# Prompt attention: P is turned and scaled in one f32 product with a diagonal of the reciprocal sums; one key staging buffer

## The chip, the cores and the metric

The kernel runs on one core of one Trainium2 chip. The metric is the device time of one execution, in microseconds (us); smaller is better. The kernel before takes 1644.46 us, the median of three runs (1641.55 to 1647.09).

## The reference, cut to what matters

One layer of a hybrid decoder is computed for a prompt of 1024 tokens and for 32 sample tokens: attention, an mLSTM and an HGRN2 side by side, an output projection, then a squared-ReLU MLP. The change lies in the attention of the prompt: 8 heads of 64, three dilated windows whose softmaxes are mixed by their own sums. The kernel folds the three into one softmax over all causal keys, with a bias that holds the relative bias and the logarithm of how many of the windows hold the key:

```
s = q @ k.T * 64 ** -0.5 + bias
m = max(s);  p = exp(s - m);  l = sum(p)
o = (p / l) @ v
```

The keys themselves are an output too (p_attn_k, s_attn_k), one row per token.

## The kernel before, in words

The program has seven phases, a to g; each of the first four ends in a barrier over all engines, and so do the last ones. Prompt attention is phase c. It is written out for each engine by hand, and the engines meet by semaphores alone.

The work is cut into 32 pairs p = (hp, i): four pairs of heads hp, and in each the eight query tiles i of 128 tokens, smallest first (line 1471). Pair i has i + 1 key tiles for each of its two heads h2, so its P has 2(i+1) blocks of 128x128. A group is up to four blocks of one head that share one PSUM bank (line 1475): two groups in a pair with i below 4, four groups in the others. Two banks, 4 and 5, take the groups in turn.

For one pair the steps are these.

- TensorE, `scores` (line 1543): q times k for both heads, into banks 0 to 3; it waits until the pair before has left these banks.
- VectorE, `biases` (line 1645): adds the bias, keeps the negated scores in one of six buffers PB, and their minimum in `negm`.
- ScalarE, `exponents` (line 1610): the exponential in place in PB, with the sums in `psum_of_exp`.
- VectorE, `scales` (lines 1652 and 1653): the reciprocal of the sums, then PB times the reciprocal, over all (i+1) x 128 columns.
- TensorE, the turning (line 1564): each block of PB is transposed with the identity as the other operand; a group waits until the group two before it has been copied (`taken_through`).
- ScalarE (line 1617) copies all groups but the last of a pair out of PSUM, VectorE (line 1601) the last one, both in `copy_groups` (line 1594).
- TensorE, the value product (line 1583): v times the turned P, for both heads; then ScalarE copies the output to `mixa` (line 1621).

The order on TensorE in turn p is: turning of p, scores of p + 3, value product of p. On VectorE: the copy of p's last group, biases of p + 3, scales of p + 2. On ScalarE: the copies of p, exponents of p + 2, the copy of the output of p.

After pair 3i + 2 TensorE transposes the keys of tile i (line 1590) into the bank that the output of the pair before has left; ScalarE copies them to one of two staging buffers (line 1627), and SP stores that to the output (line 1500). SP's queue has, between these stores, the loads of the biases of the coming head pairs (lines 1508 and 1491), which wait until biases have been used up, and loads of the sample's cache.

In turn 3 VectorE prepares the operand of the sample's key biases (line 1663), which waits for constants and `rel_bias` from memory; in turn 4 TensorE multiplies it (line 1574) and VectorE adds the mask (line 1673).

Line 1444, which the prediction uses for a price, is in phase b: for the sample's HGRN states it issues 2 x 8 f32 products of a stationary 32x128 and a moving 32x128 operand.

Of the kernel before, what the change touches and what calls it, by code (L numbers as in the profile page):

```python
# [39 lines left out]
P = 128  # L40
# [106 lines left out]
def program(nc, i_, o_):  # L147

    ctx = ExitStack()
    with ctx:  # L150
# [3 lines left out]
        def sem(name):  # L154
            return ctx.enter_context(nc.semaphore(name))
# [44 lines left out]

        R_aqk = place("R_aqk", 32768, 8448)
        R_va = place("R_va", 41216, NTILE * 512)
        R_kstage = place("R_kstage", 11264, 1024)
        R_att = place("R_att", 0, 6144)
        R_mixa = place("R_mixa", 12800, 4096)
        R_cache = [place(f"R_cache{n}", at, 3584) for n, at in enumerate(
# [391 lines left out]
                                                           sem("scan_done"), sem("gated"))  # L598
        aqk_in, va_in = sem("aqk_in"), sem("va_in")
        gate_stored = sem("gate_stored")  # L600
        k_psum, k_taken, k_stored = sem("k_psum"), sem("k_taken"), [sem(f"k_stored{n}") for n in range(2)]
        kstage = [R_kstage[:, n * 512:(n + 1) * 512] for n in range(2)]
        aqk_far = nc.dram_tensor("queries_and_keys", [8, P, NTOK], F32, kind="Internal").ap()

        def three(ap):
# [8 lines left out]
        def by_token(what, i):  # L614
            if i < NCH:
                return o_["p_" + what][0, 0, i * P:(i + 1) * P]
            return o_["s_" + what][0].rearrange("b t h e -> (b t) h e")
# [841 lines left out]
        PB = [R_att[:, n * S:(n + 1) * S] for n in range(2, 6)] + [R_pb3, R_pb4]  # L1459
        G = [R_att[:, n * S:(n + 1) * S] for n in range(2)]  # L1460
        GS = [R_gside[:, n * 256:(n + 1) * 256] for n in range(2)]
        PT = [view(R_pt, n * S, k=NCH, q=P) for n in range(2)]
        g_in, gside_in = sem("g_in"), sem("gside_in")
        s_psum, biased, exped = sem("s_psum"), sem("biased"), sem("exped")
# [32 lines left out]
        def phase_c_sync(sp):  # L1497
            def keys_out(i):
                sp.wait_ge(k_taken, i + 1)
                sp.dma_start(by_token("k", i), kstage[i % 2][0:rows(i), :].rearrange("p (h e) -> p h e", e=E))\  # L1500
                  .then_inc(k_stored[i % 2], 16)

            def bias_in(hp):
                if hp:
                    sp.wait_ge(biased, 2 * NCH * hp)
                for h2 in range(2):
                    src = bass.AP(frep.tensor, (2 * hp + h2) * P * FW + P - 1, [[FW - 1, P], [1, S]])
                    sp.dma_start(G[h2], src).then_inc(g_in, 16)

            bias_in(0)  # L1510
            bias_side_in(sp, 1)
            load_caches(sp, (0, 1, 2))
            sp.dma_start(keyrows, const("c_bias_keys")).then_inc(e_in, 16)
            sp.dma_start(keymask, const("c_key_mask")).then_inc(e_in, 16)
            sp.dma_start(bother, const("c_other_batch")).then_inc(e_in, 16)
            for t in range(NT):
                sp.dma_start(ra[32 * t:32 * t + 32, :], i_["rel_bias"]).then_inc(e_in, 16)
            load_caches(sp, (4,))
            for i in range(NTILE):
                keys_out(i)  # L1520
                if i in (2, 5):
                    bias_side_in(sp, i // 3 + 2)
                if i == 2:
                    sp.wait_ge(bkey_ready, 2)
                    load_caches(sp, (3,))
                if i in (1, 3, 5):
                    bias_in(i // 2 + 1)
            sp.wait_ge(k_stored[0], 16 * 5)
            sp.wait_ge(k_stored[1], 16 * 4)

        KEY_BIAS_AT = 4
        KEYS_AT = {3 * i + 2: i for i in range(NTILE)}
# [1 line left out]
        def phase_c_pe(pe):  # L1534
            def scores(p):
                hp, i = PAIRS[p]
                if p:
                    pe.wait_ge(biased, 2 * p)
                nk = (i + 1) * P
                for c in range(0, nk, 512):  # L1540
                    for h2 in range(2):
                        part = slice(64 * h2, 64 * h2 + 64)
                        mm = pe.matmul(PS[:, 2 * h2 + c // 512, 0:min(512, nk - c)],  # L1543
                                       aqk[part, hp, i * P:(i + 1) * P], aqk[part, 4 + hp, c:min(c + 512, nk)],
                                       start=True, stop=True)
                        if c + 512 >= nk:
                            mm.then_inc(s_psum, 1)

            pe.wait_ge(aqk_in, 16 * 8)
            pe.wait_ge(va_in, 16 * NTILE)  # L1550
            for p in range(3):
                scores(p)
            for p in range(NP):
                hp, i = PAIRS[p]
                if p == KEY_BIAS_AT + 1:
                    pe.wait_ge(bkey_ready, 2)
                for j, (h2, k0, k1) in enumerate(groups[p]):
                    gid = gsum[p] + j
                    if k0 == 0:
                        pe.wait_ge(p_scaled, 2 * p + h2 + 1)  # L1560
                    if gid >= 2:
                        taken_through(pe, gid - 1)
                    for k in range(k0, k1):
                        t = pe.transpose(PS[:, 4 + gid % 2, (k - k0) * P:(k - k0 + 1) * P],  # L1564
                                         PB[(2 * p + h2) % 6][:, k * P:(k + 1) * P], ident[:, :])
                    t.then_inc(pT_psum, 1)
                if p + 3 < NP:
                    scores(p + 3)
                taken_through(pe, gsum[p + 1])
                if p == KEY_BIAS_AT:  # L1570
                    pe.wait_ge(e_in, 112)
                    pe.wait_ge(rexp_ready, 1)
                    for n in range(2):
                        mm = pe.matmul(PS[:, 4 + n, 0:NKEY // 2], rexp, keyrows[:, n * (NKEY // 2):(n + 1) * (NKEY // 2)],
                                       start=True, stop=True)
                    mm.then_inc(bkey_psum, 1)
                if p >= 2:
                    pe.wait_ge(o_taken, p - 1)
                if p - 1 in KEYS_AT:
                    pe.wait_ge(k_taken, KEYS_AT[p - 1] + 1)  # L1580
                for k in range(i + 1):
                    for h2 in range(2):
                        mm = pe.matmul(PS[64 * h2:64 * h2 + 64, 6 + p % 2, 0:P], va[:, k, 2 * hp + h2, 0:E], PT[h2][:, k, :],  # L1583
                                       start=(k == 0), stop=(k == i))
                mm.then_inc(o_psum, 1)
                if p in KEYS_AT:
                    i = KEYS_AT[p]
                    pe.wait_ge(o_taken, p)
                    for k in range(4):
                        t = pe.transpose(PS[0:rows(i), 6 + (p + 1) % 2, k * P:(k + 1) * P],  # L1590
                                         aqk[:, 4 + k, tile_tokens(i)], ident[:, :])
                    t.then_inc(k_psum, 1)
# [12 lines left out]
        def phase_c_act(act):  # L1605
            def exponents(p):
                nk = (PAIRS[p][1] + 1) * P
                for n in (2 * p, 2 * p + 1):
                    act.wait_ge(biased, n + 1)
                    act.activation(PB[n % 6][:, 0:nk], PB[n % 6][:, 0:nk], ACT.Exp, bias=negm[:, n % 6:n % 6 + 1],  # L1610
                                   scale=-1.0, accum_out=psum_[:, n % 6:n % 6 + 1]).then_inc(exped, 1)

            exponents(0)
            exponents(1)
            for p in range(NP):
                hp, i = PAIRS[p]
                copy_groups(act, lambda o, s: act.activation(o, s, ACT.Copy), p, 0)
                if p + 2 < NP:
                    exponents(p + 2)
                act.wait_ge(o_psum, p + 1)  # L1620
                act.activation(mixa[:, hp, i * P:(i + 1) * P], PS[:, 6 + p % 2, 0:P], ACT.Copy).then_inc(o_taken, 1)
                if p in KEYS_AT:
                    i = KEYS_AT[p]
                    act.wait_ge(k_psum, i + 1)
                    if i >= 2:
                        act.wait_ge(k_stored[i % 2], 16 * (i // 2))
                    act.activation(kstage[i % 2][0:rows(i), :], PS[0:rows(i), 6 + (p + 1) % 2, :], ACT.Copy)\
                        .then_inc(k_taken, 1)

        def phase_c_dve(dve):  # L1630
# [15 lines left out]
                                             ALU.add, ALU.min, negm[:, n % 6:n % 6 + 1]).then_inc(biased, 1)  # L1646

            def scales(p):
                nk = (PAIRS[p][1] + 1) * P
                for n in (2 * p, 2 * p + 1):  # L1650
                    dve.wait_ge(exped, n + 1)
                    link("dve", dve, dve.reciprocal(rl[:, n % 6:n % 6 + 1], psum_[:, n % 6:n % 6 + 1]))
                    dve.tensor_scalar(PB[n % 6][:, 0:nk], PB[n % 6][:, 0:nk], rl[:, n % 6:n % 6 + 1], None,
                                      ALU.mult).then_inc(p_scaled, 1)

            biases(0)
# [798 lines left out]
```

## Time and profile before

| what | value |
|---|---|
| runs, median (lowest to highest) | 1644.46 us (1641.55 to 1647.09) |
| profiled execution, its own time | 1635.79 us |
| its span, first to last instruction | 1633.9 us |
| TensorE (PE) busy | 1540.9 us, 94% |
| VectorE (DVE) busy | 857.5 us, 52% |
| ScalarE (ACT) busy | 479.2 us, 29% |
| mean granted TensorE clock | 0.983 of full speed |

The profile is of one execution. Times on the time line count from the span's start. PE stands for TensorE's matrix multiplications and PEld for its weight loads; transposes are counted as multiplications too. A row of the time line gives start, length and the merged instructions of one kind, with the idle time of the engine ahead of it and what ended that in square brackets. A matrix multiplication's end is modelled: its length holds the way through the array, and several of a row overlap.

### The profile page before, as it was taken

How to read it: one execution, taken by the hardware profiler on the slowest of the kernel's cores; microseconds unless marked ns; L12 is line 12 of the kernel's file. 1: busy time of each engine (PE TensorE's matmuls, PEld its weight loads, DVE VectorE, ACT ScalarE, POOL GpSimd, SP SyncE). 2: the span in 40 equal slices, each digit the busy share in tenths (PEclk: the TensorE clock that was granted, in tenths of full speed). 3: DMA queues.
4: the chain of work that ended last, by engine and by line, in shares of the span. 5: the costliest groups of instructions: out<-in, count | busy, mean ns of one | idle time of the engine just before them, and what ended most of it. 6: DMA issues, size and time to landing. Idle time of an engine off the chain costs nothing.

```text
span 1633.9 us, 25350 instructions
## 1 busy us (share of the span) xinstructions
PE 1540.9 (94%) x10513; PEld 1353.3 (83%) x10513; DVE 857.5 (52%) x1493; ACT 479.2 (29%) x940; POOL 231.7 (14%) x339
## 2 busy tenths in 40 slices
PE   4899999899999789897999999999999999999997
PEld 3899899899989566683788888999988889999886
DVE  4682555166763576654545545444444454444446
ACT  5352321222221466543223221222212112222123
POOL 4512111968720000001300000000000000000000
PEclk9999999999999899998999999999999999999999
DMA  5323103521103731196111210111111111111102
GB/s 167 119 76 69 27 14 57 91 68 57 54 28 139 285 123 53 34 386 247 46 31 61 85 53 29 49 40 39 52 52 52 52 37 42 40 41 51 53 1 106
DMA packets 105012, 126.78 MB, mean 78 GB/s; under 512 B 27458, under 2 KB 79490, under 8 KB 103874
## 3 DMA queue, kind: packets, MB, share of 16 engines
q1 hardware_dynamic: 102834, 120.44, 23.4%
q0 software_dynamic: 2064, 4.72, 0.8%
q8 instruction: 84, 1.38, 0.4%
q14 instruction: 30, 0.25, 0.0%
HBM read 110.87 MB, written 18.98 MB: 79 GB/s over the span
## 4 chain that ended last, share of the span: by engine, by line
PE 58%; DVE 4%; DMA 2%; SPq 1%; issue 1%; ACT 1%; DVEq 0%; ACTq 0%
PE PS L331 14%; PE PS L333 14%; PE PS L332 14%; PE PS L2081 2%; PE PS L2082 2%; PE PS L2083 2%; PE PS L1772 2%; PE PS L1543 2%; PE PS L1564 2%; PE PS L1583 1%; PE PS L341 1%; PE PS L1782 1%; DMA small<-in_rel_bias 1%; DVE R_x L2356 1%; DMA R_cache<-in_cache_attn_v 1%
## 5 line engine op out<-in xcount | busy, mean ns | idle before, releaser
L331 PE MATMUL PS<-x_high,R_up 128*128 128x352 f32 x768 | 249.7, 325 | 0.0
L333 PE MATMUL PS<-x_high,R_up 128*128 128x352 f32 x768 | 247.7, 323 | 0.0
L2382 DVE TENSOR_TENSOR R_x<-R_x,PS 128x512 f32<-128x512 f32 (+1 forms) x272 | 182.0, 671 | 123.7 <-PE PS L333 117.9
L332 PE MATMUL PS<-x_low,R_up 128*128 128x352 f32 x768 | 246.8, 321 | 0.0
L2328 ACT ACTIVATE R_usq<-R_upos 128x352 f32<-128x352 f32 x96 | 47.8, 498 | 551.7 <-issue 365.4
L331 PE MATMUL PS<-R_down,R_u 128*128 128x512 f32 x512 | 202.1, 395 | 0.5 <-DVE R_u L2361 0.5
L333 PE MATMUL PS<-R_down,R_u 128*128 128x512 f32 x512 | 201.6, 394 | 0.0
L332 PE MATMUL PS<-R_down,R_u 128*128 128x512 f32 x512 | 201.1, 393 | 0.0
L2371 DVE TENSOR_SCALAR R_upos<-PS 128x352 f32<-128x352 f32 x96 | 50.3, 525 | 247.2 <-PE PS L333 242.8
L331 PEld LDWEIGHTS PS<-x_high,R_up 128*128 128x128 f32 x768 | 144.1, 188 | 6.3 <-issue 6.2
L332 PEld LDWEIGHTS PS<-x_low,R_up 128*128 128x128 f32 x768 | 144.7, 188 | 0.0
L333 PEld LDWEIGHTS PS<-x_high,R_up 128*128 128x128 f32 x768 | 144.5, 188 | 0.0
L331 PE MATMUL PS<-xn_high,R_w 128*128 128x352 f32 x408 | 135.8, 333 | 8.4 <-POOL R_w L579 3.2
L332 PE MATMUL PS<-xn_low,R_w 128*128 128x352 f32 x408 | 132.3, 324 | 0.0
L333 PE MATMUL PS<-xn_high,R_w 128*128 128x352 f32 x408 | 132.2, 324 | 0.0
L331 PE MATMUL PS<-R_w,xn_low 128*128 128x256 f32 x432 | 126.2, 292 | 0.0
L332 PE MATMUL PS<-R_w,xn_high 128*128 128x256 f32 x432 | 123.0, 285 | 0.0
L333 PE MATMUL PS<-R_w,xn_high 128*128 128x256 f32 x432 | 122.1, 283 | 0.0
L333 PEld LDWEIGHTS PS<-R_down,R_u 128*128 128x128 f32 x512 | 96.1, 188 | 22.8
L331 PEld LDWEIGHTS PS<-R_down,R_u 128*128 128x128 f32 x512 | 96.1, 188 | 22.1 <-issue 0.7
L332 PEld LDWEIGHTS PS<-R_down,R_u 128*128 128x128 f32 x512 | 96.3, 188 | 21.9
L579 POOL TENSOR_TENSOR R_w<-R_wstage,R_w 128x1024 fp32r<-128x1024 f32 x29 | 72.6, 2504 | 223.8 <-ACT R_w L574 223.8
(348 smaller groups left out, 2677.5 us busy)
## 6 DMA issues: line engine op xcount, KB each, us to landing
R_raw<-in_w_down SPq DMA_DIRECT2D x32, 512.0 KB, 4.4
R_stage<-in_w_up SPq DMA_DIRECT2D x30, 512.0 KB, 3.7
R_wstage<-in_w_in SPq DMA_DIRECT2D x28, 512.0 KB, 4.1
R_cache<-in_cache_attn_v SPq DMA_DIRECT2D x56, 256.0 KB, 9.3
R_cache<-in_cache_attn_k SPq DMA_DIRECT2D x8, 1024.0 KB, 9.4
R_cache<-in_cache_attn_k SPq DMA_DIRECT2D x24, 256.0 KB, 6.9
bias_by_distance_copies<-bias_by_distance POOLq DMA_DIRECT2D x1, 4608.0 KB, 28.3
queries_and_keys<-R_spill SPq DMA_DIRECT2D x24, 176.0 KB, 1.9
```

The source lines that it names most:

```text
L331: pe.matmul(out, ll, rh, start=(k == 0), stop=False)
L332: pe.matmul(out, lh, rl_, start=False, stop=False)
L333: mm = pe.matmul(out, lh, rh, start=False, stop=(k == n - 1))
L579: pool.tensor_tensor(parts_at(m)[1], wst[stage_of[m]], parts_at(m)[0].bitcast(F32), ALU.subtract)\
L1543: mm = pe.matmul(PS[:, 2 * h2 + c // 512, 0:min(512, nk - c)], aqk[part, hp, i * P:(i + 1) * P], aqk[part, 4 + hp, c:min(c + 512, nk)], st ...
L1564: t = pe.transpose(PS[:, 4 + gid % 2, (k - k0) * P:(k - k0 + 1) * P], PB[(2 * p + h2) % 6][:, k * P:(k + 1) * P], ident[:, :])
L1772: t = pe.transpose(PS[:, b, a * P:(a + 1) * P], cache[4 * g + b][:, k, a * P:(a + 1) * P], ident[:, :])
L2081: pe.matmul(out, XL[:, k, ts], WOH[:, k, ns], start=(k == 0), stop=False)
L2082: pe.matmul(out, XH[:, k, ts], wo_low(k)[:, ns], start=False, stop=False)
L2328: act.activation(u_sq[U % 2], u_pos[U % 2], ACT.Square).then_inc(u_squared, 1)
L2371: dve.tensor_scalar(u_pos[U % 2], PS[:, u_bank(U), 0:TG], 0.0, None, ALU.max).then_inc(u_relu, 1)
L2382: dve.tensor_tensor(part, part, PS[:, 4 + j % 4, 0:w], ALU.add).then_inc(d_taken, 1)
```

## The change

The scaling of P by the reciprocal sums is taken out. In its place VectorE writes, for each head of a pair, a 128x128 diagonal matrix: the identity times the reciprocals, in one of four buffers `DIAG`. The turning is no longer a transpose but a product with block of PB as the stationary operand and the diagonal as the moving one, which turns the block and scales it. The wait of the turning (`p_scaled`) now means that the diagonal is there.

The four diagonals take the place of the second key staging buffer. All nine stores of keys use one buffer and one semaphore, and ScalarE's copy of keys i waits for store i - 1.

```diff
-        R_kstage = place("R_kstage", 11264, 1024)
+        R_kstage = place("R_kstage", 11264, 512)
+        R_diag = place("R_diag", 11776, 512)
...
+        DIAG = [R_diag[:, n * P:(n + 1) * P] for n in range(4)]
...
-                sp.dma_start(by_token("k", i), kstage[i % 2][0:rows(i), :].rearrange("p (h e) -> p h e", e=E))\
-                  .then_inc(k_stored[i % 2], 16)
+                sp.dma_start(by_token("k", i), R_kstage[0:rows(i), :].rearrange("p (h e) -> p h e", e=E))\
+                  .then_inc(k_stored, 16)
...
-                        t = pe.transpose(PS[:, 4 + gid % 2, (k - k0) * P:(k - k0 + 1) * P],
-                                         PB[(2 * p + h2) % 6][:, k * P:(k + 1) * P], ident[:, :])
+                        t = pe.matmul(PS[:, 4 + gid % 2, (k - k0) * P:(k - k0 + 1) * P],
+                                      PB[(2 * p + h2) % 6][:, k * P:(k + 1) * P], DIAG[(2 * p + h2) % 4],
+                                      start=True, stop=True)
...
-                    if i >= 2:
-                        act.wait_ge(k_stored[i % 2], 16 * (i // 2))
-                    act.activation(kstage[i % 2][0:rows(i), :], PS[0:rows(i), 6 + (p + 1) % 2, :], ACT.Copy)\
+                    if i:
+                        act.wait_ge(k_stored, 16 * i)
+                    act.activation(R_kstage[0:rows(i), :], PS[0:rows(i), 6 + (p + 1) % 2, :], ACT.Copy)\
...
-                nk = (PAIRS[p][1] + 1) * P
                 for n in (2 * p, 2 * p + 1):
                     dve.wait_ge(exped, n + 1)
                     link("dve", dve, dve.reciprocal(rl[:, n % 6:n % 6 + 1], psum_[:, n % 6:n % 6 + 1]))
-                    dve.tensor_scalar(PB[n % 6][:, 0:nk], PB[n % 6][:, 0:nk], rl[:, n % 6:n % 6 + 1], None,
+                    dve.tensor_scalar(DIAG[n % 4], ident[:, :], rl[:, n % 6:n % 6 + 1], None,
                                       ALU.mult).then_inc(p_scaled, 1)
```

## Rows read from the trace of the kernel before

**Rows 1.** Windows: stretch, length, busy us (instructions) of each engine, clock, DMA.
```profile
541.00:571.00 30.00, 21.86 (x126) 11.39 (x126) 21.07 (x67) 16.38 (x42) 0.00 (x0) 0.86 0.88 332
571.00:689.00 118.00, 103.21 (x971) 72.81 (x970) 83.32 (x240) 77.81 (x193) 0.00 (x0) 0.99 0.20 64
```

**Rows 2.** Chain that ended last, from 541 to 689 us: shares by line.
```profile
by line: PE PS L1543 17.5%; PE PS L1564 16.6%; PE PS L1583 16.1%; DMA small<-in_rel_bias 7.5%; issue 7.4%; DVE R_att L1645 6.3%; ACT R_att L1610 4.6%; SPq L1743 3.8%; DVE R_att L1653 2.4%; DVE R_pb L1645 2.3%; ACT R_pt L1617 2.0%; PE PS L15
```

**Rows 3.** TensorE: time line of two runs of records, and three lines' instructions.
```profile
689.79 2.46 PE L1772 MATMUL PS<-ident,R_cache 128*128 128x128 f32 x21
...
L1772 PE MATMUL PS<-ident,R_cache x21: 272/272/273, 689.8 to 692.0; 128*128 128x128 f32 x21
...
504.25 2.95 PE L1444 MATMUL PS<-R_hi,R_x 32*128 32x128 f32 x25
...
L1444 PE MATMUL PS<-R_hi,R_x x32: 270/270/372, 503.9 to 507.5; 32*128 32x128 f32 x32
...
L1583 PE MATMUL PS<-R_pt,R_va x576: 272/273/476, 549.8 to 687.5; 128*64 128x128 f32 x192
```

**Rows 4.** Groups of VectorE instructions, 541 to 689 us: count, busy us, mean ns.
```profile
L1653 DVE TENSOR_SCALAR R_att<-R_att,rl 128x128 f32<-128x128 f32 (+7 forms) x44 | 22.9, 520 | 1.6
L1653 DVE TENSOR_SCALAR R_pb<-R_pb,rl 128x384 f32<-128x384 f32 (+7 forms) x20 | 10.4, 520 | 0.7
...
L1653 DVE TENSOR_SCALAR R_att<-R_att,rl 128x128 f32<-128x128 f32 x6 | 1.7, 286 | 0.2
```

**Rows 5.** Time line around the landing of the sample's bias table.
```profile
565.83 0.17 DVE L1663 MEMSET R_keys<- 128x128 f32 x1 [2.73 <-DMA small<-in_rel_bias]
...
567.05 0.62 DVE L1653 TENSOR_SCALAR R_pb<-R_pb,rl 128x768 f32<-128x768 f32 x1
...
568.70 2.54 PE L1574 MATMUL PS<-R_keys 128*128 128x464 f32 x4 [2.85 <-DVE R_pt L1601]
571.17 2.20 PE L1583 MATMUL PS<-R_pt,R_va 128*64 128x128 f32 x20
```

**Rows 6.** Time line of TensorE, 588 to 622 us (pairs 8 to 15).
```profile
588.00 0.44 PE L1564 MATMUL PS<-ident,R_pb 128*128 128x128 f32 x2
...
594.13 1.56 PE L1543 MATMUL PS<-R_aqk 64*128 64x512 f32 x8 [0.22 <-DVE negm L1645]
...
601.22 0.71 PE L1564 MATMUL PS<-ident,R_att 128*128 128x128 f32 x5
602.60 0.74 PE L1564 MATMUL PS<-ident,R_att 128*128 128x128 f32 x5 [0.68 <-DVE R_att L1653]
...
605.19 1.31 PE L1583 MATMUL PS<-R_pt,R_va 128*64 128x128 f32 x20
...
609.80 1.53 PE L1583 MATMUL PS<-R_pt,R_va 128*64 128x128 f32 x24 [0.71 <-ACT R_pt L1617]
...
616.48 1.04 PE L1564 MATMUL PS<-ident,R_att 128*128 128x128 f32 x8
617.86 1.10 PE L1564 MATMUL PS<-ident,R_att 128*128 128x128 f32 x8 [0.35 <-issue]
...
621.69 0.44 PE L1564 MATMUL PS<-ident,R_att 128*128 128x128 f32 x2
```

**Rows 7.** SP's stores of keys and their landings, one alone and all; ScalarE's second key copy.
```profile
L1500 SPq DMA_DIRECT2D out_p_k<-R_kstage x1: 1606/1606/1606, 558.9 to 558.9; - x1
...
DMA to landing us min/median/max: 11.1/11.1/11.1
...
L1500 SPq DMA_DIRECT2D out_p_k<-R_kstage x8: 337/338/1606, 558.9 to 655.9; - x8
...
DMA to landing us min/median/max: 1.6/2.0/11.1
...
578.28 0.59 ACT L1627 ACTIVATE R_kstage<-PS 128x512 f32<-128x512 f32 x1
```

More of the change, by code:

```diff
@@ L600, in program @@
         gate_stored = sem("gate_stored")
-        k_psum, k_taken, k_stored = sem("k_psum"), sem("k_taken"), [sem(f"k_stored{n}") for n in range(2)]
-        kstage = [R_kstage[:, n * 512:(n + 1) * 512] for n in range(2)]
+        k_psum, k_taken, k_stored = sem("k_psum"), sem("k_taken"), sem("k_stored")
         aqk_far = nc.dram_tensor("queries_and_keys", [8, P, NTOK], F32, kind="Internal").ap()
@@ L1527, in phase_c_sync @@
                     bias_in(i // 2 + 1)
-            sp.wait_ge(k_stored[0], 16 * 5)
-            sp.wait_ge(k_stored[1], 16 * 4)
+            sp.wait_ge(k_stored, 16 * NTILE)
         KEY_BIAS_AT = 4
```

## The prediction

> **What bounds the kernel now.** I read the engine totals, then the windows of the stage that the diff touches, the chain inside it, its prices, and last the time line of one row of eight pairs. Each view is to answer one question: which engine has no room. The stage, prompt attention, runs from 541 to 689 us and falls into two parts [rows 1]. Up to 571 us TensorE is busy 21.9 of 30.0 us; from there to the end 103.2 of 118.0 us, so 14.8 us of idle are left, while VectorE is busy 83.3. On the chain that ended last, inside the stage, TensorE's three kinds of work (scores L1543, turning L1564, values L1583) take 17.5, 16.6 and 16.1%; VectorE's scaling, L1653, takes 2.4 + 2.3% [rows 2]. The reader should see that the change takes work from an engine with a small part in the chain and gives work to the engine with the largest.
>
> **The change, part by part.** There are 32 pairs (4 head pairs by 8 query tiles i), and pair i has 2(i+1) blocks of 128x128: 72 in a row of eight pairs, 288 in all. Transposes and scalings of a pair stand in its "turning" step.
>
> *Turning, on TensorE.* A transpose leaves one record: 21 in a row take 2.46 us, so (2.46 - 0.272)/20 = 0.109 us apart, the last one's own duration taken off [rows 3]. The new instruction is a plain f32 product. Line 1444 issues 16 of those with 128 stationary and 128 moving columns and leaves 32 records, and line 1583 leaves 576 for 288 products, so a product is two records; those of line 1444 stand (2.95 - 0.27)/24 = 0.112 us apart [rows 3]. A block therefore goes from 0.109 to 0.223 us: 0.114 us more, times 288 is 32.8 us of TensorE. No row shows the same product with 128 rows and a diagonal as the moving operand; line 1444 has 32 rows and is the nearest. The bounds are 0.109 (it costs what the transpose costs) and twice 0.223; I take 0.223, since line 1583 has 128 rows and leaves the same two records.
>
> These rows settle the price, and a rule can be held beside it. The Trainium skill's page "TensorE: Matmul & The Clock Gate", section "Terms", says that transpose mode is four times faster for FP32. By that a block would go to 4 x 0.109 = 0.436 us, and 288 blocks would add 94 us instead of 33. The trace differs: two records at 0.112 us are 2.05 transposes. The same skill's "Perfetto Trace Analysis", section "Transposes", asks for transposes to be done as transposes and not as standard matmuls, which speaks against this change without a figure.
>
> *Scaling, on VectorE.* 64 scalings of 0.520 us on the mean become 64 of 128 columns, 0.286 us each [rows 4]: 64 x 0.234 = 15.0 us less, 3.7 in a row of eight. The reciprocals, and the wait for the exponents ahead of them, stay. So does what is queued behind them: the copy of a pair's last group and the next biases.
>
> *The first five pairs* (30 blocks, 3.4 us of the 32.8) come before a landing. VectorE waits 2.73 us for the sample's bias table until 565.83, TensorE idles 2.85 us ahead of line 1574 [rows 5]. VectorE has the two scalings of 0.62 us between that landing and the copy which frees line 1574; they lose 2 x 0.33 = 0.7 us. TensorE comes to line 1574 some 2.3 us later than now (1.3 + 1.0, the growth worked out below for five such pairs), which its 2.85 us cover. So the first five pairs cost nothing and may give 0.5 us. If that cover were gone, they would cost 2.3 us.
>
> *One row of eight pairs, in step.* Pairs 8 to 15 start at 588.00 and end at 621.69: 33.7 us [rows 6]. Their turning grows by 72 x 0.114 = 8.2 us. I followed TensorE, VectorE and ScalarE through them, each step by its row's duration, and asked at each pair how much later the next pair starts.
>
> Tiles i = 0 to 3 (20 blocks, 2.3 us more): the value product of these pairs waits for scores that wait for VectorE's biases (TensorE idles 0.22 us ahead of 594.13), and for copies that VectorE does late. VectorE has less to scale there, so it is less late. The start of the next pair is late by 0.3, 0.4, 0.7 and 1.3 us in turn: 1.3 of 2.3 us stay.
>
> Tiles i = 4 to 7 turn four groups through two banks, and the third waits until ScalarE has copied the first: it starts 1.38 us after the first (616.48 to 617.86) of which four transposes are 0.44, so copy and hand-over take 0.94 us. Four products take 0.89, so the third group starts at 0.89 + 0.94 = 1.83 us, 0.45 later instead of 0.9, and from there on 5, 6, 7 or 8 blocks stream at 0.114 us more each. Pair 12 shows the same pattern (601.22 to 602.60). The turning grows by 1.0, 1.1, 1.2 and 1.4 us where the blocks alone add 1.1, 1.4, 1.6 and 1.8. At i = 5 the value product idles 0.71 us until 609.80, for copies, and the longer turning swallows this wait. 4.7 - 0.7 = 4.0 us stay. A row loses 1.3 + 4.0 = 5.3 us, and three rows 15.9.
>
> In the first row, pairs 5 to 7 lose 1.1 + 1.2 + 1.4 = 3.7 us (I find no such wait at pair 5), less the 0.5 from above: 3.2. The stage ends in a barrier and the next begins by TensorE, so its loss is the kernel's.
>
> *One staging buffer.* The copy of keys i now waits for store i - 1 instead of i - 2. Stores land 2.0 us after their issue in the median; the slowest, 11.1, belongs to the one issued at 558.9, lands at 570 and the next copy comes at 578.28 [rows 7]. On SP's queue, a later store stands behind the wait for biases of a coming head pair; these are computed three pairs ahead and each store has three pairs' time. Nothing; were it exposed, ScalarE would hold the mixing copies behind it, 2 us in each of eight copies.
>
> *Clock.* At 571.17 twenty value records take 2.20 us, and 1.31 at 605.19, where the clock is full [rows 5, 6]. If busier TensorE kept the clock up there, it would give back about 1 us. I count nothing.
>
> **Sum.** 15.9 + 3.2 = 19.1 us. The profiled execution took 1635.8 us (span 1633.9 and 1.9 around it), 8.7 less than the median of the three runs, 1644.5. It would become 1654.9, and the median 1644.5 + 19.1 = 1663.6.
>
> **The rivals.**
>
> *The engines fill each other's gaps, or do not.* With all 14.8 us of idle after 571 us filled, and the scaling's part of the chain (4.7% of 148 us is 7.0) shorter by 15.0/33.3 of itself, 3.1 us: (288 - 30) x 0.114 = 29.4, less 17.9, is 11.5, less 1 for the clock 10. With nothing filled 29.4, and 32 without the first landing. I call this one case with the forecast: 1654 to 1677.
>
> *VectorE sets the pace, so the change gains.* For it: the turning waits for the scaling at the start of several pairs, and VectorE is on the chain. Price: the 3.1 us above if only the chain's scalings count, 15.0 if all do; in the middle 1635.5. It decides where a block adds less than 3.1/258 to 15.0/258 us, 0.01 to 0.06, that is, where the diagonal product costs 0.12 to 0.17 us. Against it: two records of 0.112 in each f32 product, and 103 busy us of 118. Chance 0.07.
>
> *It balances* within 0.3%, 4.9 us, which is about what a measurement of this kernel can tell from no change: it needs a product of about 0.15 us with the same idle. 0.06.
>
> *The product costs four transposes.* A block adds 0.327 us: 258 x 0.327 = 84, less the 17.9 that gaps and scaling give: 66, 1711. For it there is no row, and against it all f32 products of [rows 3]. The rule of the Trainium skill's page "TensorE: Matmul & The Clock Gate", section "Terms", is behind this case. 0.03.
>
> *The single buffer holds the chain.* 8 x 2 us on top, 1679. Against it the distances in [rows 7]. 0.02.
>
> **How the numbers follow.** The forecast with its gaps, 1654 to 1677, has 0.82. It is the likeliest, and its own value is 1663.6. The range takes it whole, and 3 us below for the spread of the runs: 1651 to 1677; the faster case, the four-transpose case and most of the balanced one are left out, with 0.18. Slower by over 0.3%: 0.82 + 0.03 + 0.02 = 0.87; within it 0.06; faster 0.07.
>
> **What would show it.** In the profile after: 576 records on the turning line, some 0.112 us apart; scalings all near 0.286 us; the stage some 19 us longer than 148; in each row of eight the growth late (tiles 4 to 7) rather than early; line 1574 still released through the landing at about 566; idle of TensorE ahead of the fifth tile's value product gone; no wait of ScalarE for a store. I am wrong if the records are 288, or if they are 576 and the stage has not grown: then TensorE's busy time here was no occupation, and VectorE had the chain.

## The result, and the profile after

The changed kernel takes 1663.55 us (median of six runs, 1656.85 to 1664.43) against 1644.15 us in the six of the kernel before; the ratio is 1.0111, with a 95% interval of 1.0091 to 1.013. That is 19.4 us more by the medians, and 15 to 21 us by the interval. The profiled execution took 1662.03 us, its span is 1660.2.

The windows of the stage, one time line and the groups say where it went. First the windows of the kernel after (length, busy us and instructions of PE, PEld, DVE, ACT and POOL, then clock and DMA), which answer to [rows 1]. The second window stops 3 us before the last value product ends, at 714.21 us.

```profile
541.00:571.00 30.00, 26.34 (x187) 19.25 (x185) 15.91 (x55) 14.24 (x38) 0.00 (x0) 0.89 0.74 278
571.00:711.00 140.00, 134.10 (x1216) 105.30 (x1217) 71.93 (x242) 82.02 (x199) 0.00 (x0) 1.00 0.20 66
```

TensorE is idle for 5.9 us of 140.0 where it was for 14.8 of 118.0. VectorE is busy for half of the 140 us. Taken alike, from the start of pair 5 to the end of the last value product, TensorE is idle for 13.6 of 114.5 us before and for 5.7 of 135.9 after (before, then after):

```profile
573.30:687.81 114.51, 100.91 (x952) 70.85 (x950) 80.24 (x232) 77.53 (x192) 0.00 (x0) 1.00 0.20 66
```

```profile
578.31:714.21 135.90, 130.17 (x1208) 103.65 (x1208) 68.97 (x234) 78.81 (x191) 0.00 (x0) 1.00 0.17 56
```

The chain inside the stage after, shares by line, which answers to [rows 2]:

```profile
by line: PE PS L1564 31.3%; PE PS L1543 16.8%; PE PS L1584 13.8%; DVE R_att L1646 8.2%; DMA small<-in_rel_bias 6.5%; issue 3.3%; SPq L1743 3.2%; DVE R_pb L1646 2.6%; PE PS L1591 2.0%; DVE R_diag L1653 1.6%; SPq L1518 1.2%; SPq L1744 1.1%; D
```

The turning went from 16.6 to 31.3% of the chain, the scaling from 4.7 to 1.6%. The two lines themselves, the records of the turning by what they read (count, ns least, median and most), and the scaling as a group (busy us, mean ns):

```profile
L1564 PE MATMUL PS<-R_diag,R_att x396: 275/275/582, 552.0 to 711.1; 128*128 128x128 f32 x198
...
L1564 PE MATMUL PS<-R_diag,R_pb x180: 275/275/377, 560.5 to 699.1; 128*128 128x128 f32 x180
...
L1653 DVE TENSOR_SCALAR R_diag<-ident,rl 128x128 f32<-128x128 f32 x64 | 18.3, 286 | 2.3
```

396 + 180 = 576 records for 288 blocks, two each; 64 scalings of 0.286 us, 15.0 us less than the 33.3 of [rows 4]. And TensorE's time line for pairs 8 to 15, with the end in the first record of pair 16, which answers to [rows 6]:

```profile
596.90 0.71 PE L1564 MATMUL PS<-R_diag,R_pb 128*128 128x128 f32 x4
...
603.85 1.56 PE L1543 MATMUL PS<-R_aqk 64*128 64x512 f32 x8
...
611.35 1.28 PE L1564 MATMUL PS<-R_diag,R_att 128*128 128x128 f32 x10
613.14 1.35 PE L1564 MATMUL PS<-R_diag,R_att 128*128 128x128 f32 x10 [0.51 <-DVE R_diag L1653]
...
616.35 1.31 PE L1584 MATMUL PS<-R_pt,R_va 128*64 128x128 f32 x20
...
621.62 1.53 PE L1584 MATMUL PS<-R_pt,R_va 128*64 128x128 f32 x24
...
629.64 3.81 PE L1564 MATMUL PS<-R_diag,R_att 128*128 128x128 f32 x32
...
636.18 0.71 PE L1564 MATMUL PS<-R_diag,R_att 128*128 128x128 f32 x4
```

The row of eight takes 636.18 - 596.90 = 39.3 us, before 33.7: 5.6 more. The 0.22 us ahead of the scores of pair 13 and the 0.71 ahead of the value product of tile 5 (now at 621.62) are gone. At tile 4 the third group starts 613.14 - 611.35 = 1.79 us after the first, where it was 1.38. Its bracket names line 1653 because the group also waits for its diagonal, but VectorE had written that one by 608.19 us; what came last is ScalarE's copy of the first group, from 612.45 to 613.05. The largest tile's turning is one piece of 32 records in 3.81 us, (3.81 - 0.275)/31 = 0.114 us apart, where it was two pieces with a wait between.

From the starts of the turnings of pairs 0, 5, 8, 16 and 24 to the end of the last value product, each profiled execution of this study gives, in us (the runs of the later sections are here already):

| kernel | pairs 0 to 4 | 5 to 7 | 8 to 15 | 16 to 23 | 24 to 31 | sum |
|---|---|---|---|---|---|---|
| before | 27.79 | 14.70 | 33.69 | 33.34 | 32.78 | 142.30 |
| after | 26.29 | 18.59 | 39.27 | 39.50 | 38.53 | 162.19 |
| single buffer alone | 26.18 | 14.70 | 33.67 | 33.33 | 32.78 | 140.67 |
| product alone | 26.46 | 18.59 | 39.28 | 39.65 | 38.69 | 162.68 |
| diagonal alone | 27.67 | 14.69 | 32.85 | 32.86 | 32.01 | 140.07 |
| scaling after the value product | 25.72 | 15.34 | 33.97 | 34.15 | 33.30 | 142.48 |
| before, key biases in turn 7 | 21.41 | 16.99 | 33.69 | 33.35 | 32.78 | 138.21 |
| after, key biases in turn 7 | 23.65 | 20.32 | 39.27 | 39.50 | 38.54 | 161.28 |
| product twice | 30.74 | 27.15 | 54.32 | 54.41 | 53.46 | 220.08 |

The stage is 162.19 - 142.30 = 19.9 us longer in the two profiled executions. Their spans differ by 26.3; the other 6.5 us lie ahead of the stage (first turning at 545.51 and 552.02), in code that the change does not touch. The last section comes back to it.

### The profile page after: what moved, and what is told of

Same layout as the page of the kernel before. It is cut to its first block, busy times and chain, and to the rows that moved or that the text cites. A ratio compares the mean times of both kernels' runs of the same rounds, so it can differ in the third digit from the quotient of the medians.

```text
span 1660.2 us, 25926 instructions
## 1 busy us (share of the span) xinstructions
PE 1578.9 (95%) x10801; PEld 1396.0 (84%) x10801; DVE 842.6 (51%) x1493; ACT 480.6 (29%) x940; POOL 231.4 (14%) x339
## 4 chain that ended last, share of the span: by engine, by line
PE 59%; DVE 4%; DMA 1%; SPq 1%; issue 1%; ACT 1%; DVEq 0%; ACTq 0%
PE PS L332 14%; PE PS L334 14%; PE PS L333 14%; PE PS L1564 3%; PE PS L2081 2%; PE PS L2082 2%; PE PS L2083 2%; PE PS L1543 2%; PE PS L1772 2%; PE PS L1584 1%; PE PS L342 1%; DVE R_att L1646 1%; PE PS L1782 1%; DMA small<-in_rel_bias 1%; DVE R_x L2356 1%
```

## The experiments

### One buffer, nothing else

The main lines of the edit, against the kernel before:

```diff
-        R_kstage = place("R_kstage", 11264, 1024)
+        R_kstage = place("R_kstage", 11264, 512)
...
-                    if i >= 2:
-                        act.wait_ge(k_stored[i % 2], 16 * (i // 2))
+                    if i:
+                        act.wait_ge(k_stored, 16 * i)
```

> The kernel before with the single key staging buffer alone; transposes and scalings as before. Theory (the loss is the products on TensorE): no difference, 1644 us within 3 us, and no wait of ScalarE's key copy for a store. Rival (the store's landing holds the chain): up to eight copies late by about 2 us each, 1648 to 1660 us.

Measured: 1640.08 us against 1638.22, ratio 0.9999 (0.9979 to 1.0019). The rows of eight are those of before to 0.02 us. The store that lands late is there in the changed kernel too, as its landings show (least, median, most, us). The second row gives the only thing that ScalarE's key copy waits for in the changed kernel (total us, times, longest); with the one buffer alone it is the same 2.4 us in 8 waits:

```profile
DMA to landing us min/median/max: 1.6/2.0/11.2
```

```profile
ACT R_kstage L1628 <- PE PS L1591: 2.4, 8, 0.3
```

It waits for TensorE's transposes of the keys, 0.3 us each, and for no store. The single buffer costs nothing.

### The product without the shorter scaling, and the shorter scaling without the product

These two, the changed kernel and the run with one buffer alone are the four corners of one square. The first keeps the scaling of all of P and turns by an f32 product with the identity (with the single buffer as well):

```diff
-                        t = pe.transpose(PS[:, 4 + gid % 2, (k - k0) * P:(k - k0 + 1) * P],
-                                         PB[(2 * p + h2) % 6][:, k * P:(k + 1) * P], ident[:, :])
+                        t = pe.matmul(PS[:, 4 + gid % 2, (k - k0) * P:(k - k0 + 1) * P],
+                                      PB[(2 * p + h2) % 6][:, k * P:(k + 1) * P], ident[:, :],
+                                      start=True, stop=True)
```

> The kernel before with the single buffer, and the turning as an f32 product with the identity; VectorE scales all of P as before. So TensorE pays and VectorE gains nothing. Theory: slower than the changed kernel by the scaling's part of the chain only, 2 to 5 us, so 1665 to 1669 us; the turning has 576 records 0.112 us apart. Rival (VectorE sets the pace of the stage and its 15 us shorter scaling is in the changed kernel's time in full): 1678 us.

Measured: 1662.11 us against 1638.22, ratio 1.0135 (1.0111 to 1.0159). The second takes the changed kernel and puts the transposes back:

```diff
-                        t = pe.matmul(PS[:, 4 + gid % 2, (k - k0) * P:(k - k0 + 1) * P],
-                                      PB[(2 * p + h2) % 6][:, k * P:(k + 1) * P], DIAG[(2 * p + h2) % 4],
-                                      start=True, stop=True)
+                        t = pe.transpose(PS[:, 4 + gid % 2, (k - k0) * P:(k - k0 + 1) * P],
+                                         PB[(2 * p + h2) % 6][:, k * P:(k + 1) * P], ident[:, :])
```

> The changed kernel with transposes by the identity in place of the products; VectorE still writes the diagonals, and P is not divided by its sums (the division is left out). So VectorE gains and TensorE pays nothing. Theory: 1 to 6 us faster than before, 1638 to 1643 us. Rival (VectorE sets the pace): 15 us faster, 1629 us. If both single effects are small against the whole, the two do not add up, and the loss is one of their meeting.

Measured: 1638.62 us against 1638.22 by the medians, ratio 0.9981 (0.9964 to 0.9999). The windows of the two stages (product alone, then diagonal alone; the first column after the length is TensorE, the third VectorE):

```profile
571.00:720.00 149.00, 140.22 (x1288) 110.57 (x1289) 91.75 (x261) 83.69 (x202) 0.00 (x0) 1.00 0.20 68
```

```profile
571.00:690.00 119.00, 104.24 (x948) 71.52 (x945) 71.82 (x243) 78.93 (x196) 0.00 (x0) 0.99 0.23 78
```

The product alone makes the whole loss: its rows of eight are 39.28, 39.65 and 38.69 us, the changed kernel's 39.27, 39.50 and 38.53. So the 15 us that VectorE saves are worth 0.3 us in these three rows once the products are there; by the whole kernels it is 0.0024 of 1640, 4 us, with intervals that overlap, and the two stages differ by 0.5 us (162.68 and 162.19). Without the products they are worth 0.8 + 0.5 + 0.8 = 2.1 us in the three rows (33.67 to 32.85 and so on), and about 0.2% of the kernel, 3 us (0 to 6 by the interval). Both are far from 15: the rival in which VectorE sets the pace falls. The product's run is in absolute time below what I expected, since the kernel before was at 1638 in that series; by the ratio it comes to 1666 on the scale of 1644, inside the 1665 to 1669. That it is 2 to 5 us slower than the changed kernel, as I expected, is not shown.

### Every product twice

```diff
+                        pe.matmul(PS[:, 4 + gid % 2, (k - k0) * P:(k - k0 + 1) * P],
+                                  PB[(2 * p + h2) % 6][:, k * P:(k + 1) * P], DIAG[(2 * p + h2) % 4],
+                                  start=True, stop=True)
                         t = pe.matmul(PS[:, 4 + gid % 2, (k - k0) * P:(k - k0 + 1) * P],
```

> The changed kernel with every turning product issued twice, the second over the first. That adds 288 products of 0.223 us, 64 us of TensorE, and nothing to any other engine. Theory: in the changed kernel TensorE is idle for 5.9 us of 140 after 571 us, so almost all of it shows: 50 to 62 us over the changed kernel, 1714 to 1726 us, and 1152 records on the turning. Rival (the turning still waits for ScalarE's copies, so that half of a longer group is absorbed as it was in the change): about 35 us, 1699 us.

Measured: 1717.5 us against 1641.86, ratio 1.0464 (1.044 to 1.0489); over the changed kernel 0.0353 of 1641.86, 58 us. The window:

```profile
571.00:760.00 189.00, 185.99 (x1687) 157.50 (x1686) 74.44 (x246) 83.02 (x199) 0.00 (x0) 1.00 0.16 55
```

A row of eight goes from 39.27 to 54.32, 15.05 us for 72 x 0.223 = 16.1 of new work: 94% shows. In the change it was 5.6 of 8.2, 68%, in the same row. The part that the stage absorbed was its idle time, and the changed kernel has nearly used it up; the rival, in which groups go on hiding behind ScalarE's copies, falls.

### The landing that covers the first five pairs

One constant moves the sample's key biases from turn 4 to turn 7, in the kernel before and in the changed one:

```diff
-        KEY_BIAS_AT = 4
+        KEY_BIAS_AT = 7
```

> The kernel before with the sample's key biases in turn 7 in place of turn 4 (one constant). Their operand then waits for nothing. Theory: the first five pairs no longer meet the landing, their 26 to 28 us go to about 21, and the kernel is 4 to 6 us faster than before, 0.9965 of it. Rival (the stall at turn 4 is covered by something else, such as the load of cache item 3 that waits for these biases): no difference.

> The changed kernel with the same constant at 7. Theory: in the changed kernel the landing hides the growth of the first five pairs, about 2.3 us; with the cover gone this shows, so the change costs 21 to 22 us against the run with the late biases alone instead of 19, and this kernel comes to about 1661 us, only 2 to 3 us faster than the changed one. Rival (the first five pairs do not grow, cover or not): 4 to 6 us faster than the changed kernel.

Measured: the kernel before with it 1636.37 us against 1641.86, ratio 0.9965 (0.9948 to 0.9982); the changed one 1661.0, ratio 1.0114 (1.0091 to 1.0136), no faster than the changed kernel at 1.0111, where I had expected 2 to 3 us; in the traces its stage is 0.9 us shorter (162.19 and 161.28). Between the two the change costs 24.6 us, more than the 21 to 22 expected. The intervals of the two ratios leave some 5 us either way; the two stages differ by 23.1 us, and 17.5 of them are the three rows of eight for which the forecast had 15.9. The landing in the changed kernel, with the biases in turn 4, answers to [rows 5]:

```profile
572.60 0.17 DVE L1663 MEMSET R_keys<- 128x128 f32 x1 [1.82 <-DMA small<-in_rel_bias]
...
573.82 0.29 DVE L1653 TENSOR_SCALAR R_diag<-ident,rl 128x128 f32<-128x128 f32 x1
...
574.80 1.79 PE L1575 MATMUL PS<-R_keys 128*128 128x464 f32 x4 [0.16 <-issue]
...
576.53 1.31 PE L1584 MATMUL PS<-R_pt,R_va 128*64 128x128 f32 x20
```

TensorE's idle ahead of that product is 0.16 us where it was 2.85 (and 1.25 in the run with one buffer): the growth of five pairs ate nearly the whole cover. Without the landing pairs 0 to 4 take 21.41 and 23.65 us, a growth of 2.2; with it 26.18 (in the run with one buffer) and 26.29, a growth of 0.1. The product for the key biases does not become free by the move. The time line of the moved one, in the kernel before:

```profile
587.01 1.79 PE L1574 MATMUL PS<-R_keys 128*128 128x464 f32 x4
588.73 1.97 PE L1583 MATMUL PS<-R_pt,R_va 128*64 128x128 f32 x32
```

Its 1.79 us now stand in pair 7, on TensorE's path; they make 1.7 of the 2.3 us by which pairs 5 to 7 are longer there. The other 0.6 lie in pair 5, whose value product now waits 0.71 us for ScalarE's copies, as that of pair 13 does in [rows 6]. In the kernel before the move gains more at the landing (26.18 to 21.41) than it pays; in the changed kernel 2.6 us are gained and 1.7 paid. Both rivals fall: nothing else covered the stall (the interval of the first run lies below 1), and the first five pairs do grow. The kernel before with the late key biases is faster than both given kernels.

### Scaling the output instead

The main lines of the edit, against the changed kernel:

```diff
+                pe.wait_ge(p_scaled, 2 * p + 2)
+                for h2 in range(2):
+                    pe.matmul(PS[64 * h2:64 * h2 + 64, 6 + p % 2, P:2 * P], RB[(2 * p + h2) % 6], ident[:, :],
+                              start=True, stop=True)
...
-                    dve.tensor_scalar(DIAG[n % 4], ident[:, :], rl[:, n % 6:n % 6 + 1], None,
-                                      ALU.mult).then_inc(p_scaled, 1)
+                    dve.tensor_copy(RB[n % 6], rl[:, n % 6:n % 6 + 1].to_broadcast([P, E])).then_inc(p_scaled, 1)
...
+                dve.tensor_tensor(mixa[:, hp, i * P:(i + 1) * P], mixa[:, hp, i * P:(i + 1) * P],
+                                  PS[:, 6 + p % 2, P:2 * P], ALU.mult).then_inc(o_taken, 1)
```

The turning is by transposes again; the reciprocals, spread and turned by a small product, meet the output.

> Transposes as before, no scaling of P. Instead the reciprocal of the sums is spread over 64 columns on VectorE and turned by one small f32 product per head (64 stationary, 128 moving columns, both heads side by side in the array) next to the output in its PSUM bank; VectorE multiplies the output by it. TensorE gets four records a pair, about 0.2 us, 7 us in all, the turning no longer waits for a reciprocal, VectorE has 64 x 0.3 us less and 32 x 0.3 us more. Theory (TensorE is the engine that sets the stage): between 3 us faster and 6 us slower than before, 1641 to 1650 us. Rival (VectorE sets the pace): about 10 us faster, 1634 us.

Measured: 1645.14 us against 1638.22, ratio 1.0024 (1.0004 to 1.0043), 4 us slower than before by the ratio and barely clear of the noise. Its stage is 1.8 us longer than that of the run with one buffer (142.48 and 140.67), and 13 of the 24 pairs of the three rows are longer by 0.22 us. The groups of the new work (records or instructions, busy us, mean ns):

```profile
L1583 PE MATMUL PS<-ident,R_diag 128*64 128x128 f32 x128 | 14.3, 300 | 2.7 <-ACT R_pt L1621 2.1
```

```profile
L1656 DVE COPY R_diag<-rl 128x64 f32<-128x64 f32 x64 | 12.5, 195 | 2.2
...
L1661 DVE TENSOR_TENSOR R_mixa<-R_mixa,PS 128x128 f32<-128x128 f32 x32 | 8.9, 277 | 2.4 <-ACT R_mixa L1625 2.4
```

VectorE does 12.5 + 8.9 = 21.4 us in place of 33.3, and the kernel is slower, for 128 more records on TensorE. Here a gain on VectorE paid with little on TensorE still loses.

## Why the prediction was right

The forecast was 1663.6 us, the median is 1663.55; the sum said 19.1, the medians say 19.4 and the stage 19.9. The mechanism held; that the time is hit to 0.1 us is luck. The interval is 6 us wide, and two misses nearly cancel: the three rows of eight grew by 1.6 us more than the sum had, and a faster clock gave back some 1.3 us ahead of pair 5 that the sum did not count.

*Price of a block.* Two records 0.112 us apart were predicted from line 1444, with 32 rows and an ordinary operand. The trace has 576 records, 0.114 apart in the largest tile, with 128 rows and a diagonal. The doubled products confirm it. By the rule of the Trainium skill's page "TensorE: Matmul & The Clock Gate", section "Terms" (transpose mode four times faster for FP32), an estimate of the new work in a row of eight is 72 x 0.327 = 23.5 us; the row grew by 5.6, and two records 0.114 us apart are 2.1 transposes, so for this form the factor is two. The same skill's "Perfetto Trace Analysis", section "Transposes", which asks for transposes as transposes, is borne out.

*One row of eight.* Predicted growth of the tiles 0 to 7: 0.3, 0.1, 0.3, 0.6 and 1.0, 0.4, 1.2, 1.4, together 5.3. Measured in pairs 8 to 15, start to start: 0.27, 0.12, 0.22, 0.62 and 1.02, 0.66, 1.35, 1.32, together 5.6. The three rows add 5.6, 6.2 and 5.8 where 15.9 was the sum. Most of the difference in the second lies in tile 5: I took the 0.71 us ahead of its value product for something that every row has, and in the second row there was almost none, so 1.05 us stay there instead of 0.66.

*First row.* Pairs 5 to 7 grew by 3.9, predicted 3.7. The first five pairs cost nothing, by the cover named. The 0.5 us that I let VectorE's shorter scaling give there came too, but has to be read from the landing on: to the start of pair 5 it is 580.49 - 574.27 = 6.22 us with one buffer alone, 581.10 - 574.88 = 6.22 with the product alone and 578.31 - 572.60 = 5.71 in the changed kernel. In the sums of pairs 0 to 4 (26.18 and 26.29) it does not show, since the landing came 0.6 us later after the start of the stage. The two ends in the run with one buffer, and pair 5 in the changed kernel:

```profile
574.27 0.17 DVE L1661 MEMSET R_keys<- 128x128 f32 x1 [1.12 <-DMA small<-in_rel_bias]
...
580.49 0.87 PE L1562 MATMUL PS<-ident,R_pb 128*128 128x128 f32 x6 [0.30 <-DVE R_bkey L1671]
```

```profile
578.31 1.60 PE L1564 MATMUL PS<-R_diag,R_pb 128*128 128x128 f32 x12 [0.47 <-DVE R_bkey L1673]
```

*Scaling.* The step that was wrong in kind is a small one: I let part of the absorbed time in tiles 0 to 3 come from VectorE being less late. The product alone absorbs as much, so it is the longer turning that fills TensorE's waits, and the 3.1 us of the lower end are not there: 2.1 us without the products in three rows, 0.3 with them.

*Buffer and clock.* Nothing for the one, as said. The other gave back more than the 0.9 us that I had left out of the sum: the key-bias product takes 1.79 us where it took 2.54, and the twenty value records behind it 1.31 us where they took 2.20. From the landing to pair 5 that is 6.22 us with one buffer, where before it was 573.30 - 565.83 = 7.47. That does not need the products, since that run has transposes and the long scaling:

```profile
578.88 1.31 PE L1581 MATMUL PS<-R_pt,R_va 128*64 128x128 f32 x20
```

The slow clock was seen where TensorE's idle time ahead of the key-bias product was longest. It was 2.85 us in the kernel before and 3.20 with the diagonal alone, and there the granted clock of pair 4 was 0.85 and 0.86; in the other runs with the biases in turn 4 it was 1.83 us or less, and the clock 1.00. The key-bias product in the run with the diagonal alone:

```profile
575.46 2.90 PE L1574 MATMUL PS<-R_keys 128*128 128x464 f32 x4 [3.20 <-DVE R_pt L1601]
```

So the 27.79 and 27.67 us of pairs 0 to 4 hold a slow clock, and 26.2 is the time to compare with. Against the run with one buffer the changed stage is 162.19 - 140.67 = 21.5 us longer.

## What to carry to other kernels

Before work is moved between engines, price it by records on the receiving engine: here a transpose leaves one, an f32 product of the same size two, and the receiving engine's idle time in that stage is all that it can absorb. What the giving engine saves counts only while it is the late one; here 15 us on VectorE were worth 2 to 3 us alone and less with TensorE full. A stall on a landing hides growth ahead of it, so remove the stall when two versions are compared, and look whether removing it is the better change.

## What was not expected of the hardware

The clock moved more time between executions than several of the terms. Ahead of the stage, in the same code, the same 32 records of line 1444 took 3.83 us in the profiled execution before and 5.36 in the one after:

```profile
503.92 3.83 PE L1444 MATMUL PS<-R_hi,R_x 32*128 32x128 f32 x32
```

```profile
508.67 5.36 PE L1444 MATMUL PS<-R_hi,R_x 32*128 32x128 f32 x32
```

Two windows of the one after show the granted clock falling in the middle of these records, from full speed, 2.4 GHz, towards its lower level, 1.2 GHz, while TensorE was busy throughout:

```profile
508.00:510.50 2.50, 2.50 (x30) 2.41 (x28) 0.42 (x1) 0.79 (x2) 0.00 (x0) 1.00 0.00 0
510.50:514.50 4.00, 4.00 (x20) 3.77 (x20) 3.17 (x5) 0.00 (x0) 0.00 (x0) 0.53 0.00 0
```

Over the first 541 us it was 0.98 before and 0.97 after on the mean (rows below, window, length and busy times as above, the clock third from the end), and the stage began 6.5 us later. The change is not the reason: no instruction ahead of the stage differs, and the changed kernel with the late key biases starts its first turning at 545.96 us, like the kernel before. That the whole 6.5 us are clock is not shown.

```profile
0.00:541.00 541.00, 496.18 (x3863) 471.07 (x3863) 293.12 (x448) 154.52 (x285) 209.09 (x323) 0.98 0.28 76
```

```profile
0.00:541.00 541.00, 496.16 (x3813) 471.13 (x3814) 291.16 (x446) 153.54 (x282) 208.76 (x323) 0.97 0.28 76
```

Inside the stage the clock stood at full speed from 571 us on with the products as with the transposes (1.00 and 0.99, with the end of the slow stretch of pair 4 in the second), so the change of instruction made no difference to it there.
